# Two token streams in a diffusion backbone step: one joint pass per layer, or the samples' pass and then the prompt's

### Which function is being tuned?

```python
def trunk_layer(x, cvec, ctx_kv, ...):
    shift1, scale1, gate1, shift2, scale2, gate2 = adaln(cvec, w_ada, b_ada)
    h = rmsnorm(x, g_attn) * (1 + scale1) + shift1
    zf, zq, zk, zv, zp = jnp.split(h @ w_in, IN_SPLITS, axis=-1)      # 1024 -> 2048
    attn = dense_attention(q, kc, vc) if ctx_kv is None else neighbourhood_attention(q, k, v, ...)
    branch_f = fourier_mix(zf) @ w_fourier
    branch_a = attn @ w_attn
    branch_p = pool_mix(zp, w_pool_grp, pool_scale) @ w_pool
    gf, ga, gp = jnp.split(jax.nn.sigmoid(h @ w_gate + b_gate), N_BRANCHES, axis=-1)
    x = x + gate1 * ((gf * branch_f + ga * branch_a + gp * branch_p) @ w_out)
    h2 = rmsnorm(x, g_ffn) * (1 + scale2) + shift2
    return x + gate2 * peer_ffn(h2, peer_wq, peer_keys, peer_u, peer_v), state

def peer_ffn(h, peer_wq, peer_keys, peer_u, peer_v):
    q = (h @ peer_wq).reshape(B, L, PEER_HEADS, 2, PEER_D_KEY // 2)   # 1024 -> 2048
    s = jnp.einsum('blhpc,hpnc->blhpn', q, peer_keys)
    sv, si = lax.top_k(s, 16)                    # 16 lists of 128 scores per token
    cand = ...                                   # sums of the two halves of a head
    top, pos = lax.top_k(cand, 16)               # per head: 16 experts of 16384
    eid = jnp.take_along_axis(cid, pos, axis=-1)
    g = jax.nn.softmax(top, axis=-1)
    ...                                          # sum of g * gelu(u[eid] . h) * v[eid]
```

### Which lines change?

Each layer now handles the tokens in two streams. First the two sample blocks go through all 72 units, as before in split matmuls, so 12 a unit. Then the 72 units are loaded a second time, and the prompt's block goes through them as plain 32-bit matmuls straight from the loaded slots, two a unit, with no high or low half. ScalarE takes over most evacuations of the prompt's small matmuls, which are done four to a bank, and the evacuation of the in and query projections of both streams. VectorE has the samples' routing, the prompt's softmax, gates and merges in one fixed order, and the prompt's routing behind them. The next layer's modulation follows the prompt's pass. The constants of the Fourier and pooling branches are loaded in each layer. The gathered rows have five buffers (first matrix) and eight (second) instead of four and four.

The matmuls of a unit, and the order on TensorE:

```diff
+                def prompt_unit(u, x, use, first, last):
+                    pe.wait_ge(raw_landed[u // 2 % 2], l * (8 * PAIRS) + 16 * (u // 4 + 1))
+                    s = u % SLOTS
+                    for h in range(2):
+                        if first:
+                            open_acc(use + h)
+                        mm = pe.matmul(accum(use + h)[:], x, raw[:, s, h * HB:(h + 1) * HB], start=first, stop=last)
+                        if last:
+                            mm.then_inc(acc_done, 1)
+                    (pe.drain() if last else mm).then_inc(raw_used, 1)
...
                 def unit(u, lt, chunk, use, first, last, beside=None):
-                    pe.wait_ge(lo_ready, l * UNITS + u + 1 + SLOTS)
+                    wait_lo(pe, l, u)
...
-                        for t in range(TB):
+                        for t in range(NB):
...
                             for n, (x, w) in enumerate(((lh, whi), (lh, wlo), (ll, whi))):
...
+                pe.wait_ge(xn_ready_p, l * 2 + 1)
+                turn_prompt("hp", XNP)
+                prompt_pass("in0", HTP, 0, halves(htp_ready, l * 4))
+                prompt_pass("in1", HTP, 0, lambda k: None)
+                for name, x, c0 in (("gf", HTP, 0), ("wf", BTP, 0), ("gp", HTP, 0), ("wp", BTP, 6), ("ga", HTP, 0), ("wa", BTP, 2)):
...
+                    prompt_pass(name, x, c0, beside_p)
+                pe.wait_ge(m_ready_p, l + 1)
+                turn_prompt("mp", MP)
+                prompt_pass("out", MRAWP, 0, halves(mrawp_ready, l * 2))
+                pe.wait_ge(xn_ready_p, l * 2 + 2)
+                turn_prompt("h2p", XNP)
+                prompt_pass("q0", HTP, 0, halves(htp_ready, l * 4 + 2))
...
+                prompt_pass("q1", HTP, 0, beside_q)
...
                 if not last:
-                    modulation(l + 1, l * FREES + C_NEXT - C_IN, l * FREED, X_NEXT)
+                    modulation(l + 1)
```

The prompt's weights on the load queue:

```diff
+                def prompt_pairs(u0, u1, source):
+                    for i, u in enumerate(range(u0, u1, 2)):
+                        if u >= SLOTS:
+                            sp.wait_ge(raw_used, l * UNITS + u - 2)
+                        else:
+                            wait_lo(sp, l, UNITS - SLOTS + u + 1)
+                        sp.dma_start(raw[:, u % SLOTS:u % SLOTS + 2, :], source(i)).then_inc(raw_landed[u // 2 % 2], 16)
```

The order on VectorE, between the samples' query projection and the gate matrix:

```diff
+                top_keys(0, 1)
+                chosen(0)
+                indexed(0)
+                scores_softmax(0)
+                gate_prompt(0, "gf")
+                scores_softmax(1)
+                probabilities_prompt(0)
+                probabilities_prompt(1)
+                merge_prompt(0, "wf")
+                top_keys(1, 1)
+                gate_prompt(1, "gp")
+                merge_prompt(1, "wp")
+                chosen(1)
+                gate_prompt(2, "ga")
+                merge_prompt(2, "wa")
+                indexed(1)
...
+                residual_prompt(lambda h: accu(ACC_USE["p", l, "out"] + h)[:], GATE1P, XTMPP)
+                normalise_prompt(2 * l + 1)
+                for t in range(NB):
+                    gates(t)
+                for m in range(2):
+                    dve.wait_ge(scoresp_ready, l * 2 + m + 1)
+                    top16([(ZP[:, k * P:(k + 1) * P], SVP[:, k, :], SIP[:, k, :]) for k in range(8 * m, 8 * m + 8)])
...
+                candidates(CANDP, SVP.rearrange("p (h q) k -> p h q k", q=2))
+                top16([(CANDP[:, h], TOPP[:, h, :], POSP[:, h, :]) for h in range(HEADS)])
...
+                for q in range(2):
+                    one_hot(OHP, PABP[:, q])
...
+                dve.tensor_scalar(ROWID[:], ROWF, float(l * KEYS * KEYS), None, ALU.add)
+                dve.drain().then_inc(rowid_ready, 1)
+                if not last:
+                    modulation(l + 1)
```

More of the change, by code:

```diff
@@ L96 @@
 BESIDE += [[]] * (2 * (U_OUT - U_WA))
[L97 to L119, removed]
+assert _step >= STEPS + 2
+UBUF, VBUF = 5, 8
+AHEAD = 5
 GT = 16
@@ L126, with _bank_tables, modulated, passed @@
 GGROUPS = KEYS // GN
-BODY = 2 * GN
+NSTG = TS // GT
+def _bank_tables():
+    acc_use, acc_free, n, freed = {}, [], 0, {"v": 0, "a": 0}
+    def modulated(m):
+        nonlocal n
+        acc_use["ada", m] = n
+        acc_free.extend(("modr", m * 12 + i + 1) for i in range(12))
+        n += 12
+    def passed(key, blocks, who, by_block=False):
+        nonlocal n
+        acc_use[key] = n
+        for h in range(2):
+            for t in range(blocks):
+                acc_free.append((who, freed[who] + (2 * t + h if by_block else blocks * h + t) + 1))
+        freed[who] += 2 * blocks
+        n += 2 * blocks
+    modulated(0)
+    for l in range(DEPTH):
+        for s, blocks in (("s", NB), ("p", 1)):
+            for name, _, _ in PASSES:
+                passed((s, l, name), blocks, "a" if name in BY_ACT_PASSES else "v", name == "out")
+        if l + 1 < DEPTH:
+            modulated(l + 1)
+        passed(("s", l, "v"), NB, "v", True)
+    aux_use, aux_free, m, freed = {}, [], 0, {"v": 0, "a": 0}
+    def small(who, *keys):
+        nonlocal m
+        for key in keys:
+            aux_use[key] = m
+            freed[who] += 1
+            aux_free.append((who, freed[who]))
+            m += 1
+    small("v", ("ada", 0, 0), ("ada", 0, 1))
+    for l in range(DEPTH):
+        for k in range(KC):
+            small("v", ("hs", l, k))
+        small("v", *[("gate", l, g) for g in range(2)])
+        small("v", *[("bs", l) + x for i in BESIDE for x in i])
+        small("v", *[("ms", l, k) for k in range(KC)])
+        small("v", *[("h2s", l, k) for k in range(KC)])
+        small("a", *[("qs", l, j) for j in range(4)])
+        small("a", *[("ss", l, 0, t, q) for t in range(NB) for q in range(2)])
+        small("a", *[("qs", l, j) for j in range(4, 8)])
+        small("a", *[("ss", l, 1, t, q) for t in range(NB) for q in range(2)])
+        small("a", *[("hp", l, g) for g in range(2)])
+        for u in sorted(BESIDE_P):
+            small("v" if BESIDE_P[u][0] == "s" else "a", ("bp", l) + BESIDE_P[u])
+        small("a", *[("mp", l, g) for g in range(2)])
+        small("a", *[("h2p", l, g) for g in range(2)])
+        small("a", *[("h2a", l, g) for g in range(2)])
+        small("a", ("qp", l, 0), ("qp", l, 1), ("sp", l, 0), ("sp", l, 1), ("qp", l, 2), ("qp", l, 3), ("sp", l, 2), ("sp", l, 3))
+        if l + 1 < DEPTH:
+            small("v", ("ada", l + 1, 0), ("ada", l + 1, 1))
+        small("v", *[("it", l, t) for t in range(NB)])
+        small("a", *[("g", l, i) for i in range(TS // 4)])
+    return acc_use, acc_free, aux_use, aux_free
@@ L130, in build @@
+ACC_USE, ACC_FREE, AUX_USE, AUX_FREE = _bank_tables()
+assert all(AUX_USE["g", l, 0] % 2 == 0 for l in range(DEPTH))
 def build(nc, a, o):
@@ L277, in build @@
         rows_stored = sem("rows_stored")
+        raw_landed = [sem("raw_landed0"), sem("raw_landed1")]
+        raw_used = sem("raw_used")
+        pair_landed = [sem("pair_landed0"), sem("pair_landed1")]
+        hi_ready = sem("hi_ready")
+        lo_ready = sem("lo_ready")
+        unit_used = sem("unit_used")
+        x_ready_p = sem("x_ready_p")
+        ms_ready_p = sem("ms_ready_p")
+        rstd_ready_p = sem("rstd_ready_p")
+        xn_ready_p = sem("xn_ready_p")
+        htp_ready = sem("htp_ready")
+        zp_ready = sem("zp_ready")
+        kv_stored = sem("kv_stored")
+        pconst_landed = sem("pconst_landed")
+        small_ready_p = sem("small_ready_p")
+        four_done_p = sem("four_done_p")
+        bgate_landed_p = sem("bgate_landed_p")
+        gate_sum_p = sem("gate_sum_p")
+        gate_ready_p = sem("gate_ready_p")
+        s_ready_p = sem("s_ready_p")
+        p_ready_p = sem("p_ready_p")
+        pn_ready_p = sem("pn_ready_p")
+        pt_ready_p = sem("pt_ready_p")
+        att_done_p = sem("att_done_p")
+        m_ready_p = sem("m_ready_p")
+        mrawp_ready = sem("mrawp_ready")
+        gate1p_landed = sem("gate1p_landed")
+        h2a_ready = sem("h2a_ready")
+        keysp_landed = sem("keysp_landed")
+        pqp_ready = sem("pqp_ready")
+        pqtp_ready = sem("pqtp_ready")
+        scoresp_ready = sem("scoresp_ready")
+        topp_ready = sem("topp_ready")
+        expp_ready = sem("expp_ready")
+        rowid_ready = sem("rowid_ready")
+        urow_landed = [sem(f"urow_landed{i}") for i in range(UBUF)]
+        vrow_landed = [sem(f"vrow_landed{i}") for i in range(VBUF)]
+        urow_used = sem("urow_used")
+        vrow_used = sem("vrow_used")
+        dot_ready = sem("dot_ready")
+        coef_ready = sem("coef_ready")
+        gate2p_landed = sem("gate2p_landed")
         x_ready = sem("x_ready")
@@ new lines, in layer @@
+                pairs(U_Q + 8, U_PEER, weights(a["peer_wq"], UW))
+                prompt_pairs(U_IN, U_IN + 8, weights(a["w_in"], 0))
+                for t, src in ((dft_p, "dft_p"), (pool_p, "pool_p")):
+                    sp.dma_start(t, a[src]).then_inc(pconst_landed, 16)
```

(181 more changed lines are left out.)

1201 lines of the change are left out of this document (688 added, 513 removed).

### What does the profiler show before the change?

The page is one execution under the profiler, slowest core; times in us unless marked ns, Lnnn a source line. Parts: engine busy times, 40 slices in busy tenths (PEclk is TensorE's granted clock), DMA queues, the critical chain, the costliest instruction groups (busy, mean ns, idle before and its releaser), DMA issues.

```text
span 3136.7 us, 42521 instructions
## 1 busy us (share of the span) xinstructions
PE 2641.8 (84%) x14476; PEld 2118.3 (68%) x14476; DVE 2326.8 (74%) x4457; ACT 1220.3 (39%) x2214; POOL 1345.0 (43%) x986
## 2 busy tenths in 40 slices
PE   7899979956899999998969989841679999998995
PEld 1476668235788878877857767631578888887785
DVE  0326545998688888888973554499868988998897
ACT  0213322136344444454432222211645544554553
POOL 0353343347444544343436334423744553443552
PEclk9999989989999999999989999875999999999998
DMA  8832232645999999999963323200589999999995
GB/s 286 268 115 88 93 121 88 229 136 164 349 356 354 351 350 345 354 348 349 349 224 130 101 88 108 105 17 0 161 303 351 361 359 342 368 359 339 349 370 206
DMA packets 241739, 763.15 MB, mean 243 GB/s; under 512 B 32145, under 2 KB 103377, under 8 KB 204369
## 3 DMA queue, kind: packets, MB, share of 16 engines
q1 hardware_dynamic: 156208, 485.56, 43.0%
q0 software_dynamic: 73728, 268.47, 22.9%
q10 hardware_dynamic: 11680, 7.78, 0.9%
HBM read 725.53 MB, written 39.95 MB: 244 GB/s over the span
## 4 chain that ended last, share of the span: by engine, by line
DVE 28%; issue 24%; DMA 24%; POOL 7%; DVEq 7%; PE 5%; ACT 3%; ACTq 1%; POOLq 0%; SPq 0%; PEldq 0%; PEld 0%
DMA raw<-in_experts 21%; POOL wlo L506 7%; DVE wlo L1456 6%; DVE u L1489 6%; DVEq L1491 5%; DVE u L1445 4%; ACT whi L688 3%; PE acc L838 3%; DVE z L1467 3%; DVE u L1322 2%; DVE u L1319 2%; DVE u L1478 1%; PE acc L815 1%; DMA u<-in_u_rows,rowid 1%; DVE z L1326 1%
## 5 line engine op out<-in xcount | busy, mean ns | idle before, releaser
L558 POOL DMA_INDIRECT u<-in_v_rows,rowid x256 | 444.2, 1735 | 786.2 <-DVE z L1467 748.7
L1456 DVE TENSOR_TENSOR wlo<-raw,whi 128x1024 fp32r<-128x1024 f32 x512 | 626.9, 1225 | 173.2 <-ACT whi L688 136.8
L1054 PE MATMUL aux<-lt_hi,whi 128*128 128x256 f32 x2048 | 607.8, 297 | 121.9 <-DVE wlo L1456 121.3
L688 ACT ACTIVATE whi<-raw 128x1024 fp32r<-128x1024 f32 x512 | 537.9, 1052 | 339.8 <-DMA raw<-in_experts 339.4
L1054 PE MATMUL aux<-lt_lo,whi 128*128 128x256 f32 x2048 | 585.1, 286 | 0.0
L1054 PE MATMUL aux<-lt_hi,wlo 128*128 128x256 f32 x2048 | 584.6, 285 | 0.0
L506 POOL TENSOR_TENSOR wlo<-raw,whi 128x1024 fp32r<-128x1024 f32 x144 | 356.4, 2478 | 498.9 <-ACT whi L610 498.9
L1054 PEld LDWEIGHTS aux<-lt_hi,whi 128*128 128x128 f32 x2048 | 396.9, 194 | 200.6 <-DVE wlo L1456 181.0
L1066 PE MATMUL acc<-whi,bt_hi 128*128 128x512 f32 x1024 | 414.5, 405 | 15.0 <-DVE bt_lo L1486 14.8
L1066 PE MATMUL acc<-wlo,bt_hi 128*128 128x512 f32 x1024 | 402.2, 393 | 0.0
L1066 PE MATMUL acc<-whi,bt_lo 128*128 128x512 f32 x1024 | 401.8, 392 | 0.0
(11 more groups left out here) (169 smaller groups left out, 3753.3 us busy)
## 6 DMA issues: line engine op xcount, KB each, us to landing
raw<-in_experts SPq DMA_DIRECT2D x256, 1024.0 KB, 7.3
raw<-in_w_ada SPq DMA_DIRECT2D x96, 512.0 KB, 4.9
gmat<-u SPq DMA_DIRECT2D x32, 1024.0 KB, 5.1
z<-gmat SPq DMA_DIRECT2D x32, 1024.0 KB, 10.4
raw<-in_w_gate SPq DMA_DIRECT2D x24, 1024.0 KB, 5.2
raw<-in_w_in SPq DMA_DIRECT2D x16, 1024.0 KB, 5.5
raw<-in_peer_wq SPq DMA_DIRECT2D x16, 1024.0 KB, 5.1
u<-in_b_gate SPq DMA_DIRECT2D x6, 1536.0 KB, 7.7
```

The costliest lines, as they stand in the source:

```text
L558: pool.indirect_dma_start(VROWS[:, j % GBUF, :], None, a["v_rows"], row).then_inc(vrow_landed[j % GBUF], 16)
L688: act.activation(whi[:, i % SLOTS], raw[:, i % SLOTS], ACT.Copy).then_inc(expert_hi, 1)
L1054: mm = pe.matmul(b[:, 0:TE], w[:, slot, c * P:(c + 1) * P], x[:, c, P:T], start=(c == 0 and i == 0), stop=(c == KC - 1 and i == 2))
L1456: dve.tensor_tensor(wlo[:, i % SLOTS], raw[:, i % SLOTS], whi[:, i % SLOTS].bitcast(F32), ALU.subtract)\
```

### How fast was the old version?

| what | value |
|---|---|
| time, median of 3 | 3128.2 us |
| profiled execution | 3138.57 us, span 3136.7 us |
| PE busy | 2641.8 us (84%) |
| PEld busy | 2118.3 us (68%) |
| DVE busy | 2326.8 us (74%) |
| ACT busy | 1220.3 us (39%) |
| POOL busy | 1345.0 us (43%) |
| granted TensorE clock, mean | 0.948 |
| DMA | 763.15 MB, mean 243 GB/s |

### What was expected?

No single engine was taken to bound a layer's mixing passes until both streams are merged. Second layer +10 us, first +45, expert loops unchanged; forecast 3178 us, 8 in 10 between 3105 and 3245.

### What happened to the run time?

Change in run time: -0.45%.

The changed kernel takes 3118.6 us, the median of 8 runs (3109.27 to 3127.24), against 3128.7 us before (8 runs, 3126.62 to 3140.69). The ratio of the means is 0.9955 with a 95% interval of 0.9934 to 0.9976: slightly faster, by less than half a per cent, and clear of the noise. The profiled execution has a span of 3118.3 us, 18.4 less than the 3136.7 of before.

A forecast was written before the change was run, and what follows sets the result against it.

The forecast's parts named there:

- The expert loop reads the same bytes and stays: Expert loops of both layers: same bytes read, at 365 GB/s, so no change in their time.
- The samples' pass takes 310 us, 130 less: Second layer's samples' pass: 12 matmuls, 2.8 us a unit; with two thirds of the small work 310 us, 130 less.
- The prompt's pass, two plain matmuls a unit straight from the loaded slots, takes 200 us: Second layer's added pass: 138 us for 72 units, 160 with two pairs, 200 with small work and waits.
- The prompt's own routing, 50 us, lies open: After the second layer's prompt pass: top-16 over its second half, candidates and one-hots come last and alone, about 50 us.
- Outside the loops the second layer costs +10, the first +45: Second layer 565 against 555 us; first layer's modulation, about 90 us, comes behind the prompt's pass and outlasts 50 us of routing.
- The sign of the second layer: Second layer's passes and routing were to get slower: 310 + 200 + 50 + 5 = 565 us against 555, so +10.
- The road to "faster": Overlapping landings give 1.9 us a unit, samples' pass 280 us, both layers together 3080 us; faster had chance 0.25.

### Why was the prediction wrong?

**What set the outcome.** The two expert loops became 69.5 us shorter (829.7 to 788.8 and 816.7 to 788.1), and this outweighed the 59.6 us that the first layer's passes cost. The loops gained because the gathers of the prompt's expert rows go out at another moment of the step: released by VectorE's product with the first-matrix row, and no longer by its addition of the second-matrix row. Before, the first gather of a step went out 1.39 us behind the issue of a pair of expert weights and the second mostly 2.84 us behind it; now one goes 1.17 us ahead of the pair and the other 1.04 us behind. Two runs show that the release is the cause. The kernel before with that release alone changed, by one wait, took 3064.3 us against 3134.8 (ratio 0.978). The changed kernel with the old release and the old order of gathers put back and all its buffers kept took 3172.2 us (ratio 1.011), where the old order alone had taken 3115.5. In the loops that one wait is worth 61.0 of the 69.5 us (1646.2 against 1585.2 us for both). The remaining 8 us go with the rows that the changed kernel fetches ahead of the loops, and the total shows no gain from them.

**"The expert loop reads the same bytes and stays": the step that failed.** The forecast gave the loops, and with them the new buffers and order of the gathers, no change at all. The bytes are the same, but the rate did not stay. It was taken from one row, 365 GB/s; over 2400 to 3000 us the kernel before moved 353 GB/s and the changed one 368. Where nothing holds it up VectorE takes 5.77 us a step (in the changed kernel a product begins at 2741.14, the next at 2746.91), an estimated 739 us for 128 steps; loops of 817 and 830 us held some 80 to 90 more, which a change in the gathers could reach. ScalarE's waits for expert weights fell from 339.4 us in the whole run to 151.6. VectorE's own waits for gathered rows would not have shown this: they were 9.6 us in all. The gathers act on the weights beside them.

**"The samples' pass takes 310 us, 130 less": right in the time.** It took 314 and 305 us, where the joint passes had taken 427 and 425, so 113 and 121 less. A unit is then 12 matmuls at 0.23 us, and GpSimd's 2.48 us for a low half stood close under it.

**"The prompt's pass, two plain matmuls a unit straight from the loaded slots, takes 200 us": right.** From the samples' last matmul to the end of the prompt's scores it took 201 us in the first layer, and 195 in the second. The plain 32-bit matmuls of the second layer spread over 183 us, 2.5 us a unit with their small work, at 223 GB/s and 141 us of TensorE: neither engine nor queue full.

**"The prompt's own routing, 50 us, lies open": right.** Behind the second layer's prompt pass TensorE is busy 3.26 us of 54.

**"Outside the loops the second layer costs +10, the first +45": right in the sum, and partly by luck.** Measured were -1.8 and +59.6, together 57.8 for 55. The sign of the second layer was missed: its terms came to 305, 195 and 54 us, 554 in all where 565 had been put. In the first layer the cost was 14.6 us above the forecast, and the two misses nearly cancel. That layer pays since its modulation, 94 us, now follows the prompt's pass instead of lying under the routing; with its ends it takes 102 us from the prompt's scores to the gate matrix.

**The total.** For the streams alone the direction forecast was right: with the old gather in the changed kernel it is slower than before, 3169.7 against 3135.4 us, ratio 1.011, where the forecast of 3178 meant 1.016. (Its terms, 3128.2 + 10 + 45, add up to 3183; the figure was 5 us less.) The forecast for the whole change missed by about 60 us, and the loops' 69.5 us are what it had left out. The road to "faster" that was named (1.9 us a unit for the prompt, a samples' pass of 280 us) was not the one taken.

**What is not settled.** How the moment of issue acts inside the queues was not isolated. The traces show three things that go with it. First, a gathered megabyte takes less of the DMA engines' time: in 400 us of the second loop, 44.6% for 66.63 MB before is 2.68 us per MB, and 42.9% for 69.46 MB after is 2.47; with the one wait changed in the kernel before it is 2.48 (42.9%, 69.22 MB), and with the old wait in the changed one 2.71 (44.4%, 65.60 MB). The queue lines of 2500 to 2900 us, weights (q1) and gathers (q0), in packets, MB and share of the 16 engines' time, before and then after:

```profile
q1 hardware_dynamic: 10311, 75.04, 49.1%
q0 software_dynamic: 18298, 66.63, 44.6%
```

```profile
q1 hardware_dynamic: 10739, 78.15, 52.2%
q0 software_dynamic: 19067, 69.46, 42.9%
```

The expert weights themselves (q1) take no less: 2.62 and 2.67 us per MB. Second, the gather instructions become regular: before, the second-matrix gathers of 2400 to 3000 us last 936, 1140 and 3751 ns (least, median, most), and after 933, 937 and 942, behind a first-matrix gather of about 1904. The length goes with what VectorE does beside it: the gather of 3.74 us at 2743.58 ran while VectorE worked without a gap, and that of 1.14 us at 2749.35 met one of 0.58 us.

```profile
L558 POOL DMA_INDIRECT u<-in_v_rows,rowid x95: 936/1140/3751, 2404.5 to 2996.7; - x95
```

```profile
L680 POOL DMA_INDIRECT u<-in_v_rows,rowid x100: 933/937/942, 2402.4 to 2999.2; - x100
```

Third, one gather now goes ahead of the weights' pair in nearly every step, by 1.17 us. Which of these is cause and which is consequence stays open. The Trainium skill, page "SBUF — State Buffer", section "SBUF: two separate sides", states that GpSimd writes the descriptors of its own DMAs and cannot write them while VectorE runs an instruction in a mode that takes both ports, of which the two engines share one pair; its example is a 32-bit copy. The instructions of VectorE in this loop are no copies but products, additions and differences of two inputs, so whether that rule reaches them is open. The spread of the gather's length with its place in VectorE's step, 0.94 to 3.75 us, looks like such a hold, but no run here shows that the port is the reason.

### What carries over to other kernels?

A wait that never binds its consumer can still set the pace, through the moment at which it lets a transfer go: where a loop is near the limit of its DMA engines, try another instruction of the step as the releaser before adding buffers or moving work. When a change touches a ring's depth, ask what instruction the ring's wait will then hang on. And before a large restructuring is costed, put the small changes that ride with it apart; here one of them was worth more than the whole.

### What did the runs show of the hardware that was not expected?

- The loop's rate depends on when the gathers are issued, at equal bytes: 353 GB/s with the DMA engines busy 0.93 of the time, and 370 GB/s at 0.95 with one wait changed. The Trainium skill, page "DMA: Bandwidth & Descriptors", section "Specifications", gives a limit of about 358 GB/s from HBM for a core, worked out as half of what two cores share. Here a single core ran, and the 370 GB/s measured over 600 us, all of it loads and gathers, lie above that figure; the measurement decides.
- Rows asked for two steps ahead (loops of 786.5 and 782.5 us, in the kernel before with one wait changed) served as well as rows asked for five and up to eight ahead (788.8 and 788.1 us, the changed kernel): they land in 6.6 to 7.6 us at the median, and a step is about 6. Rows that come late cost far more than depth ever gave: with four buffers each and the first-matrix row issued behind the next pick's second-matrix row, the changed kernel took 3377.8 us against 3118.6.
